# Output projection and second norm as one stage, one shared area for transposed rows, and strided transposes in the experts

**Profile.** The page is one execution under the profiler, slowest core; times in us unless marked ns, Lnnn a source line. Parts: engine busy times, 40 slices in busy tenths (PEclk is TensorE's granted clock), DMA queues, the critical chain, the costliest instruction groups (busy, mean ns, idle before and its releaser), DMA issues. The chain is left out here.

```text
span 3240.2 us, 32583 instructions
## 1 busy us (share of the span) xinstructions
PE 2719.7 (84%) x11060; PEld 1483.0 (46%) x11061; DVE 1191.3 (37%) x2575; ACT 734.5 (23%) x1203; POOL 557.9 (17%) x348
## 2 busy tenths in 40 slices
PE   5999977677969999999996699977677898889884
PEld 2587544443634444444443368544443343334332
DVE  3557447734342222222221477348425111111112
ACT  2123552301002222222221222442210121111211
POOL 0022005300002222222221005005000111212210
PEclk7999987778779999999998799887777899999997
DMA  5110005410347879999996311006124699999995
GB/s 197 52 46 20 1 4 176 137 52 39 140 179 243 247 249 372 374 366 354 365 345 181 90 59 39 1 15 197 52 94 185 233 357 370 375 362 371 360 357 158
DMA packets 210154, 632.87 MB, mean 195 GB/s; under 512 B 40501, under 2 KB 104501, under 8 KB 175561
## 3 DMA queue, kind: packets, MB, share of 16 engines
q1 hardware_dynamic: 177162, 529.56, 42.9%
q0 software_dynamic: 32832, 101.22, 13.1%
HBM read 569.89 MB, written 79.17 MB: 200 GB/s over the span
## 5 line engine op out<-in xcount | busy, mean ns | idle before, releaser
L2062 DVE TENSOR_TENSOR ex_sig<-ex_sig,ex_ps_g 128x256 f32<-128x256 f32 x111 | 46.8, 421 | 1083.3 <-ACT ex_sig L2094 1083.3
L2162 PE MATMUL ex_ps_g<-moe_w_gu,ex_rowsT 128*128 128x512 f32 x704 | 316.4, 603 | 6.6 <-DMA moe_w_gu<-in_exp_w_up 4.1
L1930 POOL DMA_INDIRECT ex_rows<-h_rows,ex_at_in x113 | 153.2, 1356 | 860.4 <-DVE ex_at_in L2019 831.5
L2162 PE MATMUL ex_ps_g<-ex_w_gu,ex_rowsT 128*128 128x512 f32 x592 | 260.2, 592 | 0.0
L539 PE MATMUL p_ps<-w_in_t,hT 128*128 128x256 f32 x1056 | 230.8, 380 | 3.7 <-PE p_ps L539 3.1
L1941 POOL DMA_INDIRECT expert_sums<-ex_res,ex_at_out x111 | 175.7, 1583 | 311.0 <-ACT ex_res L2088 149.2
L2157 PE MATMUL ex_ps_g<-moe_w_gu,ex_rowsT 128*64 128x512 f32 x496 | 177.0, 679 | 60.9 <-DMA ex_w_gu<-in_exp_w_up 38.9
L2094 ACT ACTIVATE ex_sig<-ex_ps_g 128x256 f32<-128x256 f32 x111 | 42.7, 385 | 795.2 <-PE ex_ps_g L2162 480.5
L539 PEld LDWEIGHTS p_ps<-w_in_t,hT 128*128 128x128 f32 x1056 | 199.6, 190 | 35.2 <-issue 8.6
L2162 PEld LDWEIGHTS ex_ps_g<-moe_w_gu,ex_rowsT 128*128 128x128 f32 x704 | 132.8, 194 | 159.5 <-issue 155.6
L2157 PE MATMUL ex_ps_g<-ex_w_gu,ex_rowsT 128*64 128x512 f32 x464 | 167.9, 675 | 39.3 <-DMA moe_w_gu<-in_exp_w_up 20.4
(11 more groups left out here) (369 smaller groups left out, 3782.5 us busy)
## 6 DMA issues: line engine op xcount, KB each, us to landing
moe_w_gu<-in_exp_w_gate SPq DMA_DIRECT2D x64, 1024.0 KB, 12.9
moe_w_gu<-in_exp_w_up SPq DMA_DIRECT2D x64, 1024.0 KB, 17.6
moe_w_down<-in_exp_w_down SPq DMA_DIRECT2D x64, 1024.0 KB, 13.5
ex_w_gu<-in_exp_w_gate SPq DMA_DIRECT2D x64, 1024.0 KB, 12.4
ex_w_gu<-in_exp_w_up SPq DMA_DIRECT2D x64, 1024.0 KB, 16.1
ex_w_down<-in_exp_w_down SPq DMA_DIRECT2D x64, 1024.0 KB, 15.7
rec_w_mod<-in_w_mod SPq DMA_DIRECT2D x80, 512.0 KB, 4.7
w_in_t<-in_w_in SPq DMA_DIRECT2D x22, 1024.0 KB, 5.3
```

Source lines behind the costliest of these rows:

```text
L1930: pool.indirect_dma_start(out=rows[:, b % 2, :], out_offset=None, in_=h_dram[:, :], in_offset=bass.IndirectOffsetOnAxis(ap=at_in[:, b, :], ...
L2162: last = nc.tensor.matmul(ps_g[:, 0:2 * HID], rowsT[:, k * P:(k + 1) * P], w[:, :, k, :], start=(k == 0), stop=(k == KT - 1))
```

**Old kernel.**

| | before |
|---|---|
| median of 3 runs | 3240.21 us |
| the profiled execution: its own time, its span | 3242.01 us, 3240.2 us |
| TensorE busy | 2719.7 us (84%) |
| VectorE busy | 1191.3 us (37%) |
| ScalarE busy | 734.5 us (23%) |
| expert loads, bytes of each issue, gate / up / down | 1024 KB each |
| TensorE weight loads of the row transposes | 888 of 142 ns |

**Task.**

```python
x = x + mx[2] * (jnp.concatenate([y_glob, y_conv, y_win, y_rec], axis=-1) @ w_out)
tokens = modulate(rms_norm(x, norm2_g), mx[3], mx[4]).reshape(b * n, d)
if with_ctx:
    ...
    cx = cx + mc[2] * (jnp.concatenate([yc_glob, yc_conv, yc_win, yc_rec], axis=-1) @ w_out)
    hc2 = modulate(rms_norm(cx, norm2_g), mc[3], mc[4]).reshape(b * l, d)
    tokens = jnp.concatenate([tokens, hc2], axis=0)
f = moe_ffn(tokens, ...)      # 64 experts, 8 of them for each token, and a shared one
# an expert: hid = silu(xb @ w_gate[e]) * (xb @ w_up[e]);  (hid @ w_down[e]) * wt
x = x + mx[5] * f[:b * n].reshape(b, n, d)
```

**Change tried.**

- The output projection and the second norm are one stage that goes tile by tile: both halves of a tile's projection, its addition, its norm, its store; the tile's transposes come behind the next tile's matmuls. The broadcast rows of scale and shift are made between the first matmuls. The weights of the projection lie in an area that the mixers have left.
- One area, `rowsT`, holds in turn the first normed rows, the mixers' outputs, the second normed rows, and then a fourth buffer of expert weights.
- The normed rows are stored in plain order; the transposes of the norm and of the experts read every eighth element instead.
- The down weights are loaded with two neighbouring rows in one partition (runs of twice the length), and the transposes of the hidden values read every second element.

```diff
+def every(ap, n, k):
+    return ap.rearrange("p (j k) -> p k j", k=n)[:, k, :]
...
-                    if kind == 0:
-                        o.then(nc.vector.scalar_tensor_tensor(h[:, i % 2, :], x[:, i, :], rs[:, i:i + 1], mul[:, s, :], ALU.mult, ALU.mult))
-                        nc.vector.tensor_tensor(h[:, i % 2, :], h[:, i % 2, :], add[:, s, :], ALU.add).then_inc(h_ready, 1)
-                    else:
-                        o.then(nc.vector.scalar_tensor_tensor(sq[:, :], x[:, i, :], rs[:, i:i + 1], mul[:, s, :], ALU.mult, ALU.mult))
-                        o.then(nc.vector.tensor_tensor(h[:, i % 2, :].rearrange("p (k j) -> p j k", k=KT), sq[:, :].rearrange("p (j k) -> p j k", k=KT),
-                                                       add[:, s, :].rearrange("p (j k) -> p j k", k=KT), ALU.add))
-                        dve.sem_inc(h_ready, 1)
...
-def out_projection(nc, A, g, layer):
-    jobs = [(h, i) for h in range(2) for i in range(tiles_out(layer))]
+def out_and_norm(nc, A, g, layer, h_dram):
+    x, cst, yT = g["x"], g["cst"], g["rowsT"]
+    hT = yT
+    jobs = [(i, h) for i in range(tiles) for h in range(2)]
+    spreads = [(kind, s) for kind in (2, 4, 3) for s in range(streams)]
+    w = g["pt"][:, :, :].rearrange("p t n -> p (t n)")[:, 0:2 * KT * BANK].rearrange("p (h k n) -> p h k n", h=2, k=KT)
...
             @block.sync
...
+                sp.dma_start(gr[:, :], A["norm2_g"][layer:layer + 1, :].broadcast_to([P, D])).then_inc(gain_in, 16)
+                for i in range(tiles):
+                    sp.wait_ge(h_ready, i + 1)
+                    sp.dma_start(h_dram[i * P:(i + 1) * P, :], h_tok[:, i % 2, :]).then_inc(stored[i % 2], 16)
...
             @block.tensor
+                def turn(i):
+                    pe.wait_ge(h_ready, i + 1)
...
+                    for k in range(KT):
+                        last = nc.tensor.transpose(pt[:, i % 2, k * P:(k + 1) * P], every(h_tok[:, i % 2, :], KT, k), cst[:, C_ID:C_ID + P])
+                    last.then_inc(turned, 1)
+                spread_rows(0, 2)
+                for n, (i, h) in enumerate(jobs):
                     if i == 0:
                         pe.wait_ge(w_in[h], 16)
...
                     for k in range(KT):
                         last = nc.tensor.matmul(ps[:, n % 4, :], yT[:, k, i * P:(i + 1) * P], w[:, h, k, :], start=(k == 0), stop=(k == KT - 1))
                     last.then_inc(done, 1)
+                    if i == 0:
+                        spread_rows(2 * n + 2, 2 * n + 4)
+                    elif h:
+                        turn(i - 1)
+                turn(tiles - 1)
...
             @block.scalar
+                for i in range(tiles):
+                    act.wait_ge(added, 2 * i + 2)
...
+                    nc.scalar.activation(sq[:, :], x[:, i, :], ACT.Square, accum_out=ss[:, i:i + 1]).then_inc(squared, 1)
+                    act.wait_ge(varied, i + 1)
+                    nc.scalar.activation(rs[:, i:i + 1], rs[:, i:i + 1], ACT.Sqrt).then_inc(rooted, 1)
+                    if i:
+                        keep(i - 1)
+                keep(tiles - 1)
...
             @block.vector
+                for i in range(tiles):
...
+                        gated_add(nc.vector, o, g, gate, ps[:, n % 4, :], i, h, tmp[:, :]).then_inc(added, 1)
...
+                    o.then(nc.vector.scalar_tensor_tensor(h_tok[:, i % 2, :], x[:, i, :], rs[:, i:i + 1], mul[:, s, :], ALU.mult, ALU.mult))
+                    nc.vector.tensor_tensor(h_tok[:, i % 2, :], h_tok[:, i % 2, :], add[:, s, :], ALU.add).then_inc(h_ready, 1)
...
 def load_down(sp, A, layer, r, pos, w, sem):
-    sp.dma_start(w[:, :, :], A["exp_w_down"][layer:layer + 1, bass.ds(e, 1)].rearrange("a e (k p) n -> p (a e k) n", p=P)).then_inc(sem, 16)
+    sp.dma_start(w[:, :, :], A["exp_w_down"][layer:layer + 1, bass.ds(e, 1)].rearrange("a e (p k) n -> p (a e k) n", p=P)).then_inc(sem, 16)
...
-        w_gu = r["w_gu"] + [sb(f"w_gu{j}", [P, 2, KT, HID]) for j in range(2, NW)]
+        spare = g["rowsT"][:, :, :].rearrange("p k t -> p (k t)")
+        w_gu = r["w_gu"] + [sb("w_gu2", [P, 2, KT, HID]), spare[:, 0:2 * KT * HID].rearrange("p (m k n) -> p m k n", m=2, k=KT)]
...
-                        last = nc.tensor.transpose(ps_x[:, k * P:(k + 1) * P], rows[:, b % 2, k * P:(k + 1) * P], ident)
+                        last = nc.tensor.transpose(ps_x[:, k * P:(k + 1) * P], every(rows[:, b % 2, :], KT, k), ident)
...
-                        last = nc.tensor.transpose(ps_h[:, m * P:(m + 1) * P], mixed[:, m * P:(m + 1) * P], ident)
+                        last = nc.tensor.transpose(ps_h[:, m * P:(m + 1) * P], mixed[:, :].rearrange("p (c m) -> p m c", m=2)[:, m, :], ident)
```

More of the change, by code:

```diff
@@ L201, in build @@
         mods = [sb(f"mods{l}", [P, 3, BANK]) for l in range(DEPTH)]
+        g["rowsT"] = sb("rowsT", [P, KT, TOK])
         h_dram = nc.dram_tensor("h_rows", (TOK, D), F32).ap()
@@ L215, in build @@
                 g["cum"] = sb(f"log_gate_sums{layer}", [P, 2, NT, 2, P + 1], stack=mix)
[L216 to L219, removed]
+                with nc.sbuf_tensor(f"w_in_t{layer}", [P, 2, KT, CW], F32) as w:
+                    norm_rows(nc, A, g, layer, 0, "norm1_g", g["rowsT"], None, NT, w)
+                    projections(nc, A, g, layer, g["rowsT"], w)
+                g["yT"] = g["rowsT"]
                 attention(nc, A, g, layer)
@@ L222, in build @@
                 recurrence(nc, A, g, layer)
-                out_projection(nc, A, g, layer)
+                out_and_norm(nc, A, g, layer, h_dram)
             moe(nc, A, g, layer, h_dram, y_dram)
@@ L392, in _ @@
                     for k in range(KT):
-                        last = nc.tensor.transpose(pt[:, i % 2, k * P:(k + 1) * P], h[:, i % 2, k * P:(k + 1) * P],
-                                                   cst[:, C_ID:C_ID + P])
+                        part = h[:, i % 2, k * P:(k + 1) * P] if kind == 0 else every(h[:, i % 2, :], KT, k)
+                        last = nc.tensor.transpose(pt[:, i % 2, k * P:(k + 1) * P], part, cst[:, C_ID:C_ID + P])
                     last.then_inc(turned, 1)
@@ L435, in _ @@
                             dve.wait_ge(stored[i % 2], 16 * (i // 2))
-                    if kind == 0:
-                        o.then(nc.vector.scalar_tensor_tensor(h[:, i % 2, :], x[:, i, :], rs[:, i:i + 1], mul[:, s, :], ALU.mult, ALU.mult))
-                        nc.vector.tensor_tensor(h[:, i % 2, :], h[:, i % 2, :], add[:, s, :], ALU.add).then_inc(h_ready, 1)
-                    else:
-                        o.then(nc.vector.scalar_tensor_tensor(sq[:, :], x[:, i, :], rs[:, i:i + 1], mul[:, s, :], ALU.mult, ALU.mult))
-                        o.then(nc.vector.tensor_tensor(h[:, i % 2, :].rearrange("p (k j) -> p j k", k=KT), sq[:, :].rearrange("p (j k) -> p j k", k=KT),
-                                                       add[:, s, :].rearrange("p (j k) -> p j k", k=KT), ALU.add))
-                        dve.sem_inc(h_ready, 1)
+                    o.then(nc.vector.scalar_tensor_tensor(h[:, i % 2, :], x[:, i, :], rs[:, i:i + 1], mul[:, s, :], ALU.mult, ALU.mult))
+                    nc.vector.tensor_tensor(h[:, i % 2, :], h[:, i % 2, :], add[:, s, :], ALU.add).then_inc(h_ready, 1)
 def w_in_chunk(A, layer, c):
@@ L1428, in gated_add @@
     return dve.tensor_tensor(x[:, i, h * BANK:(h + 1) * BANK], x[:, i, h * BANK:(h + 1) * BANK], tmp, ALU.add)
-def out_projection(nc, A, g, layer):
-    yT = g["yT"]
-    jobs = [(h, i) for h in range(2) for i in range(tiles_out(layer))]
-    streams = 2 if tiles_out(layer) > NTX else 1
-    with ExitStack() as es:
[L1437 to L1443, removed]
+def out_and_norm(nc, A, g, layer, h_dram):
+    x, cst, yT = g["x"], g["cst"], g["rowsT"]
+    hT = yT
+    tiles = tiles_out(layer)
+    streams = 2 if tiles > NTX else 1
+    jobs = [(i, h) for i in range(tiles) for h in range(2)]
+    spreads = [(kind, s) for kind in (2, 4, 3) for s in range(streams)]
+    w = g["pt"][:, :, :].rearrange("p t n -> p (t n)")[:, 0:2 * KT * BANK].rearrange("p (h k n) -> p h k n", h=2, k=KT)
+    with ExitStack() as es:
+        sb = lambda n, s: es.enter_context(nc.sbuf_tensor(f"on_{n}_{layer}", s, F32))
+        gate = sb("gate", [P, 2, D])
+        tmp = sb("tmp", [P, BANK])
+        gr = sb("gain", [P, D])
+        mul = sb("mul", [P, 2, D])
+        add = sb("add", [P, 2, D])
+        h_tok = sb("h_tok", [P, 2, D])
+        sq = sb("sq", [P, D])
+        ss = sb("ss", [P, NT])
+        rs = sb("rstd", [P, NT])
+        ps = es.enter_context(nc.psum_tensor(f"on_ps_{layer}", [P, 4, BANK], F32))
+        pt = es.enter_context(nc.psum_tensor(f"on_ps_t_{layer}", [P, 2, 2 * BANK], F32))
+        names = "w0 w1 gain_in spread rows own done added squared varied rooted h_ready turned kept stored0 stored1"
+        with stage(nc, f"outn{layer}", names) as (block, w0, w1, gain_in, spread, rows, own, done, added, squared, varied, rooted, h_ready,
```

(89 more changed lines are left out.)

**Estimate beforehand.** A chain of stages on one core was taken as the bound. Savings of 28.0 and 16.8 us, less 9.5 and 5.3 on TensorE, net about 30, plus 4 from down loads, gave 3207 us, between 3192 and 3266.

**After the run.** New time over old: 0.9893, so faster.

The changed kernel takes 3202.81 us, median of four runs (3198.76 to 3212.45), against 3239.22 us before: a ratio of 0.9893, 95% interval 0.9867 to 0.992, or 36.4 us less. The profiled execution after took 3198.95 us, its span is 3197.2 us, 43.0 us under the span profiled before; that pair lies near opposite ends of the two kernels' runs, so its difference is larger than that of the medians.

A forecast was written before the change was run, and what follows sets the result against it.

The forecast's parts named there:

- the fused stage: Output projection and second norm, both layers: takes away 28.0 and 16.8 us, net gain about 30 us after TensorE's added work.
- What is left behind the projection: End of the projection: only the last tile's norm remains, about 9.4 us (5.6 a tile, about 4 fixed).
- What TensorE takes on: TensorE's projection stream: added transposes and broadcast rows cost 9.5 us in the first layer, 5.3 in the second.
- The plain addition: Second norm on VectorE: the 1.91 us strided addition becomes plain, hidden but for the last tile.
- The second half of the output weights: Start of the projection: must now land for the second job, which the slow first job should cover; no size given.
- The longer down runs: Down loads in the expert loops: longer runs shorten DMA work a little, 4 us allowed, an estimate without a row.
- The strided weight loads: Row transposes on TensorE: weight loads reading one element in eight taken as free, which no row shows.
- a slow-down to 220 ns: Row transposes: loads slow from 142 ns, costing 40 and about 18 us, ending near 3264 us; chance of slower 0.28.

**Why the prediction was right, and where its terms were off.**

The kernel became 36.4 us or 1.1% faster, and the main cause is the overlap: the second norm of a tile runs on ScalarE and VectorE while TensorE projects the next tile. With projection and norm as two stages again the kernel took 3231.82 us against 3202.81 us. With one stage but the whole norm behind the projection it took 3221.83 us, so by the whole times the overlap is 19.0 of those 29.0 us, and the stage boundary that is gone (a barrier, and a start in which the norm waits for its gain row and its broadcast rows) is 10.0. In the stretches of the traces from the output projection to the routing the overlap is 23.3 of 26.6 us, or an estimated 16.0 when the slower pace of the norm in that experiment is taken off.

- **The time and the way.** About 30 us were forecast from the fused stage and 4 us from the down loads: 3207 us, between 3192 and 3266. It became 3202.81 us. The mechanism is the one that was named. That the total came so near is partly luck: the stretches gave 34.3 us in place of 30, and the down loads nothing that the runs show in place of 4.
- **What is left behind the projection.** The estimate for the last tile's norm was 9.4 us: 5.6 us for a tile and about 4 us for the rest, from the difference between six tiles' norm and four tiles' norm in the kernel before. The trace after has 9.7 us in both layers, in place of 37.4 and 26.2. The sum is right, and its two parts are not. Before, VectorE scaled the first and the last tile of each layer here:

```profile
790.20 1.29 DVE L441 SCALAR_TENSOR_TENSOR h_sq<-x_res,h_rstd,mul_row 128x1024 f32<-128x1024 f32 x1
...
807.43 1.28 DVE L441 SCALAR_TENSOR_TENSOR h_sq<-x_res,h_rstd,mul_row 128x1024 f32<-128x1024 f32 x1 [0.22 <-DVE h_tok L442]
...
2397.11 1.28 DVE L441 SCALAR_TENSOR_TENSOR h_sq<-x_res,h_rstd,mul_row 128x1024 f32<-128x1024 f32 x1
...
2407.40 1.29 DVE L441 SCALAR_TENSOR_TENSOR h_sq<-x_res,h_rstd,mul_row 128x1024 f32<-128x1024 f32 x1 [0.22 <-DVE h_tok L442]
```

That is a tile every 3.4 us, not 5.6. Of the 11.2 us between the layers 4.0 lie ahead of the first tile: from the last matmul to it are 12.7 us in the first layer and 8.7 in the second, where the first layer makes the broadcast rows of a second stream. The tile was taken too dear and the rest too cheap, and that the two errors met at 9.4 is luck. What the 9.7 us are made of is 1.5 us for the gated addition, 1.8 for the Square and the root, 2.5 for scaling and shifting, 2.0 for the transposes, 1.1 for their copy and 0.8 to the first load of the routing stage.
- **What TensorE takes on.** The prediction charged 9.5 us and 5.3 us for the transposes and broadcast rows in TensorE's stream. From the first matmul to the last it became 92.8 in place of 85.2 us, and 59.7 in place of 57.8: 7.6 and 1.9 us. This term was too large, in the second layer most of all, and that is most of why the stretches are 34.3 us shorter together, not 30. A tile's transposes took 0.9 us of the stream, where their eight weight loads had been added up to 1.1. In the second layer only one of the two broadcast rows stands between the matmuls, for 1.13 us; the other is made with the gate's row while TensorE still waits for the weights. And the second layer's first job took 8.61 us where it had taken 9.8, which is not the change: with the short down runs put back it took 9.77 us and with the permuted rows put back 10.20, both with the stage still fused, and the 1.9 us were 3.1 and 3.5 there.
- **The plain addition.** The rows are now stored in plain order, so VectorE's addition is no longer strided. It was called hidden but for the last tile, which is right for the fused stage: with the permuted, strided addition put back (1.90 in place of 1.22 us) the kernel took 3200.96 us. With projection and norm in two stages it is most of the 7.7 us by which the two stretches were shorter than in the kernel before, since there VectorE sets the pace of the norm: a tile every 2.5 to 2.8 us in place of 3.4.
- **The second half of the output weights.** TensorE's second job, the other half of the first tile, was to find its weights loaded; TensorE has no wait there. The broadcast rows come first, and the matmuls follow them at 704.02 in the first layer.
- **The longer down runs.** This is the term that missed. The down weights are loaded in runs of twice the length, and 4 us were allowed for it, a term that no row showed; put alone into the kernel before, the longer runs gave a ratio of 1.0 (0.9984 to 1.0016). There DMA packets fell from 210154 to 193769 and the DMA engines' share and rate stayed (0.83 and 286 GB/s against 0.82 and 285 in the first layer's routing and experts). The Trainium skill, page "DMA: Bandwidth & Descriptors", section Specifications, puts the smallest transfer for line rate at 512 bytes. The trace agrees as far as it goes: 128 packets fewer in each load of 1024 KB are runs of 8 KB in place of 4 KB, both far above that, and no gain is seen.
- **The strided weight loads.** The loads of the row transposes, which now read every eighth element, were taken as free, with a slow-down to 220 ns as the way to a slower kernel. Both halves are partly so: they did slow, from 142 to 190 ns, and they cost nothing, since eight transposes take 1.04 us in either order and the kernel with contiguous loads put back took the same time (3200.96 us). The Trainium skill, page "TensorE: Matmul & The Clock Gate", section "Back-to-back issue gap", has weight loads and matmuls pipelined, so that both set the spacing. The trace agrees that they are pipelined: seven loads of 190 ns lie in 0.84 us. At these lengths the loads do not set the spacing here, as it did not grow with them. How much longer they could get before they show was not tried.

One thing stays open. In the profiled executions the first layer's routing and experts took 957.4 and 958.3 us in the two kernels with short down runs and 945.5 to 952.3 us in the five with long ones, and the second layer's 796.1 and 796.6 against 796.4 to 805.3. The averages differ by 9.4 us less and 3.5 us more, 5.9 us in all, one execution of each kernel. The whole times do not confirm it: short runs put back gave 3204.96 against 3202.81 us. So a gain of a few us is neither shown nor excluded, and the cause of the shorter first loop is not known. The shared area and the new place of the output weights were not taken back by themselves; they stay in the kernel with two stages again, which is 6.0 us under the kernel before (3231.82 against 3237.80), no more than the 7.7 us that its two stretches are shorter.

**What to carry to other kernels.**

Where a stage bound by TensorE is followed by one bound by VectorE and ScalarE over the same tiles, turn the loop to run tile by tile and put each tile's transposes one tile later in TensorE's stream: all but the last tile's chain goes out of sight, at the price of its few instructions on TensorE. Price what stays behind by following the last tile's own chain, row by row: a price from two sizes of a stage takes in whatever else differs between the sizes, here 4.0 of 11.2 us for one more stream's rows. A slower instruction counts only where the pace of its engine follows it: look at the time of the group, not at the mean of one.

**What the runs showed of the hardware that was not expected.**

A weight load of 128 fp32 columns in a transpose slows by about the same whether it reads every second element (the hidden values, 141 to 198 ns) or every eighth (142 to 190 ns). The Trainium skill, page "SBUF — State Buffer", section "Door 1: The DMA port swizzle", says that a step of up to four fp32 costs nothing, as consecutive accesses fall in one line of 16 bytes. The trace differs for these loads, a step of two is already the slow case, and the measurement decides. 190 ns is also what the contiguous loads of the output projection's matmuls take (the median of 320), so it is the contiguous load of a transpose that is short; why is not shown.

TensorE's clock makes the last tile's transposes dearer than the others: 1.05 us for eight behind a tile's matmuls, 1.97 us after 5.00 us of idleness. The windows of the changed kernel over a tile's matmuls and over the last transposes have granted clocks of 1.00 and 0.50, that is 2.4 and 1.2 GHz:

```profile
771.61:785.35 13.74, 13.74 (x35) 6.08 (x33) 4.91 (x8) 2.27 (x4) 0.00 (x0) 1.00 0.09 39
791.40:793.40 2.00, 1.97 (x8) 1.57 (x8) 0.00 (x0) 0.00 (x0) 0.00 (x0) 0.50 0.61 250
```
